# A streamed decoder layer on eight cores: two 2 MB weight units become one 4 MB transfer for most blocks of the second MLP matrix

## Chip, cores, metric

One Trainium2 chip, all 8 cores, one launch. Each core computes 64 of the 512 tokens and reads every weight itself, from its own copy. The metric is the device time in microseconds of the slowest core; lower is better.

## The reference, cut to what matters

With DEPTH = 1 only layer 0 runs: a conformer convolution mixer and a squared-ReLU MLP, both pre-normed and modulated by projections of the vector c, all in float32.

```python
mod = silu(c) @ ada_w + ada_b                     # 2048 -> 6 * 2048
sh1, sc1, g1, sh2, sc2, g2 = split(mod, 6)
h = rms_norm(x, norm1_g) * (1 + sc1) + sh1
y = conformer_conv(h, ...)                        # 2048 -> 4096, GLU, conv of width 31, LayerNorm, silu, 2048 -> 2048
x = x + g1 * y
h = rms_norm(x, norm2_g) * (1 + sc2) + sh2
x = x + g2 * (square(relu(h @ mlp_w1)) @ mlp_w2)  # 2048 -> 8192 -> 2048
out = rms_norm(x, final_g)
```

The change is in how `mlp_w2` (8192 x 2048) is read and multiplied. A sum over the 8192 inner channels may take them in any order, as long as the hidden values and the rows of `mlp_w2` are matched.

## The kernel before

All weights are laid out by the host as one array `stream` of 136 units, each 128 rows of 16 KB (2.097 MB, `UNIT` = 4096 floats a row), in the order in which the kernel uses them (`stream_order`, L68). SyncE (SP) sends them one after the other into `raw`, a ring of `SLOTS` = 7 slots of 16 KB in each of the 128 partitions. Before it issues unit n it waits until unit n - 7 has been used (`wait_used`, L221), and it issues in order, so one late slot holds back all that follow. `dealt` (L53) deals a unit's rows over the partitions: partition 4c + d takes row 32d + c, so that four neighbouring partitions read rows 512 KB apart, and the next four begin 16 KB further on.

The kinds of units:

- "ada": two rows of the modulation's projections, used by DVE as products with silu(c) (L623).
- "in" and "out": the mixer's two matrices, used by PE straight from `raw`.
- "up" and "down": the MLP's two matrices, `mlp_w1` and `mlp_w2`, in 16 blocks j of 512 inner channels. Each block has two "up" and two "down" units. The order is up 0, up 1, down 0, up 2, down 1, and so on, then up 14, up 15, down 13, down 14, down 15.
- The last 8 units are "ada" again (for g2); they come in pieces of 1 MB and less (`TAIL`, L98, issued in L247).

An MLP unit is used in two pieces of 2048 columns (`PIECES`, L107). For each piece ACT rounds it to float32r (`whi`, L431), DVE takes the rest (`wlo`, L732), and PE multiplies both with the stationary high and low parts of the activations (L258). The slot is free once DVE has made the second piece's `wlo`. There are 3 buffers for `whi` and for `wlo`.

Between "up" and "down" of a block, the hidden sums lie in PSUM with the tokens in the partitions. ACT copies them to `hid_rows` (`copy_hidden`, L532), in the order that the dealt rows of "down" need (`dealt_columns`, L58); PE turns them four times 128 columns (`turn_hidden`, L371), ACT applies the relu (L543) and makes the high half of the square (L547), DVE makes the square (L753) and the low half (L758). This happens three to five pieces after the block's last "up" piece, fixed by `copy_before` and `high_before` (L550). The copy of block j must be over before PE begins "up" of block j + 2 (L388).

Of the kernel before, what the change touches and what calls it, by code (L numbers as in the profile page):

```python
# [23 lines left out]
ACT = mybir.ActivationFunctionType  # L24

P = 128
# [12 lines left out]
UNIT = 8 * N  # L39
ADA_PER_UNIT = UNIT // D  # L40
SLOTS = 7
# [3 lines left out]
HB = FF // N  # L45
# [4 lines left out]
GROUPS = 32  # L50


def dealt(rows):  # L53

    return rows.rearrange("(d c) n -> c d n", c=GROUPS)


def dealt_columns(row):  # L58

    return row.rearrange("t (i d c) -> t i c d", i=HC, c=GROUPS)  # L60


def in_order(row):

    return row.rearrange("t (i c d) -> t i c d", i=HC, c=GROUPS)


def stream_order():  # L68

    units = [("ada", (SC1 + k, SH1 + k)) for k in range(KC)]  # L70
    for b in range(IN_BLOCKS):
        units += [("in", b, 0), ("in", b, 1), ("ada", (G1 + 2 * b, G1 + 2 * b + 1))]
    k = 0
    for u, n in enumerate(ADA_BEFORE_OUT):
        units += [("ada", (SC2 + k + i, SH2 + k + i)) for i in range(n)] + [("out", u)]
        k += n
    for j in range(HB):
        units += [("up", j, 0), ("up", j, 1)]
        if 0 < j < HB - 2:
            units += [("down", j - 1, 0), ("down", j - 1, 1)]  # L80

    units += [("down", j, half) for j in range(HB - 3, HB) for half in range(2)]

    return units + [("ada", (G2 + k, G2 + k + 1)) for k in range(0, KC, ADA_PER_UNIT)]


UNITS = stream_order()
NU = len(UNITS)


TAIL_UNITS = KC // ADA_PER_UNIT
# [16 lines left out]
UP_LAST = {UNITS[u][1]: p for p, (u, _) in enumerate(PIECES) if UNITS[u][0] == "up"}  # L108

HID_AFTER = [4] * (HB - 1) + [7]  # L110

PARAMS = [("ada_b", 6 * KC), ("norm1_g", KC), ("norm2_g", KC), ("final_g", KC), ("b_in", 2 * KC), ("b_dw", KC),
          ("ln_g", KC), ("ln_b", KC), ("b_out", KC), ("w_dw", KC * TAPS), ("mask", HALO)]
# [6 lines left out]
def trunk_kernel(nc, x, c, par, stream, out):  # L120
    with ExitStack() as ctx:
        def sb(name, shape, dt=F32, scope=ctx):
            return scope.enter_context(nc.sbuf_tensor(name, shape, dt, align_bytes=64))

        def sem(name):
            return ctx.enter_context(nc.semaphore(name))


        raw = sb("raw", [P, SLOTS, UNIT])
        with ExitStack() as early:  # L130
            xh = sb("xh", [P, KC, TH], scope=early)
            h = sb("h", [P, KC, TH], scope=early)
            u = sb("u", [P, KC, TH], scope=early)
# [17 lines left out]
        hid_rows = sb("hid_rows", [P, 2, N])  # L151
# [12 lines left out]
        ps = ctx.enter_context(nc.psum_tensor("ps", [P, 8, N], F32))  # L164
# [4 lines left out]
        UP_BANK, HID_TURN, FIN_TURN, FIN_BANK = (4, 5), (6, 7), (6, 7, 4, 5), 0  # L169
# [14 lines left out]

        c_in, x_in, par_in, out_done = sem("c_in"), sem("x_in"), sem("par_in"), sem("out_done")
        raw_in = [sem(f"raw_in{i}") for i in range(SLOTS)]
        tail_in = [sem(f"tail_in{i}") for i in range(len(TAIL))]
        ones_set, ident_clear, ident_set, fold_set = sem("ones_set"), sem("ident_clear"), sem("ident_set"), sem("fold_set")
        c_spread, cs_ready, warm = sem("c_spread"), sem("cs_ready"), sem("warm")
# [13 lines left out]
        hid_copied, hid_turned, relu_done = sem("hid_copied"), sem("hid_turned"), sem("relu_done")  # L203
# [8 lines left out]
        def slot(unit):  # L212
            return raw[:, unit % SLOTS, :]

        def wait_unit(eng, unit):
            eng.wait_ge(raw_in[unit % SLOTS], 16 * (unit // SLOTS + 1))

        def index_of(kind, unit):
            return sum(UNITS[i][0] in kind for i in range(unit))

        def wait_used(eng, unit):  # L221

            kind = UNITS[unit][0]
            if kind == "ada":
                eng.wait_ge(ada_used, ADA_PER_UNIT * (index_of(("ada",), unit) + 1))
            elif kind in ("in", "out"):
                eng.wait_ge(f32_used, index_of(("in", "out"), unit) + 1)
            else:
                eng.wait_ge(wlo_done, max(p for p, q in enumerate(PIECES) if q[0] == unit) + 1)
# [8 lines left out]
        @block.sync  # L238
        def _(sp):
            for unit in range(NU):  # L240
                if unit >= SLOTS:
                    wait_used(sp, unit - SLOTS)
                if unit < NU - TAIL_UNITS:
                    sp.dma_start(slot(unit), dealt(stream[unit])).then_inc(raw_in[unit % SLOTS], 16)
                for i, (_, _, of, at, _, n) in enumerate(TAIL):
                    if of == unit:
                        sp.dma_start(slot(unit)[:, at:at + n], dealt(stream[unit][:, at:at + n])  # L247
                                     ).then_inc(tail_in[i], 16)
            for i, (a, b) in enumerate(STORES):
                sp.wait_ge(out_ready, i + 1)  # L250
                sp.dma_start(dealt(out[:, a * T:b * T]), normed[:, a:b, :].rearrange("p k t -> p (k t)")
                             ).then_inc(out_done, 16)
            sp.wait_ge(out_done, 16 * len(STORES))

        @block.tensor
        def _(pe):
# [40 lines left out]
            for b in range(IN_BLOCKS):  # L297
                if b >= 2:
                    pe.wait_ge(rows_ready, b - 1)
                for k in range(KC):  # L300
                    unit = unit_at["in", b, k // 8]
                    if k % 8 == 0:
                        wait_unit(pe, unit)
                    if b == 0:
                        pe.wait_ge(h_ready, k + 1)
                    last = mm(ps[0:TH, IN_BANK[b % 2], :], h[:, k, :], slot(unit)[:, k % 8 * N:(k % 8 + 1) * N],
                              k == 0, k == KC - 1)
                    if k % 8 == 7:
                        last.then_inc(f32_used, 1)
                    if k == 3 and b >= 1:  # L310
                        turn_in(b - 1)
                    if k == 11 and b >= 2:
                        ln_sums(b - 2)
# [18 lines left out]
            for q in range(ROW_UNITS):  # L332
                wait_unit(pe, unit_at["out", q])
                for kk in range(2):
                    k = 2 * q + kk
                    pe.wait_ge(z_ready, k + 1)
                    for n in range(NB):
                        lo = (kk * NB + n) * N
                        last = mm(ps[0:T, n, :], z[:, k, :], slot(unit_at["out", q])[:, lo:lo + N], k == 0)
                last.then_inc(f32_used, 1)  # L340
# [75 lines left out]
        def _(act):  # L416
# [20 lines left out]
            for n in range(NB):  # L437
                ins = act.activation(cs[:, n * N:(n + 1) * N], ps[:, n, :], ACT.Silu)
# [25 lines left out]
            def copy_rows(b):  # L464
                act.wait_ge(f32_used, 2 * b + 2)
                if b >= 2:
                    act.wait_ge(in_turned, b - 1)
                act.activation(in_order(rows[0:TH, b % 2, :]), dealt_columns(ps[0:TH, IN_BANK[b % 2], :]), ACT.Copy).then_inc(rows_ready, 1)  # L468
# [35 lines left out]
            for n in range(NB):  # L504
                act.wait_ge(f32_used, 2 * IN_BLOCKS + ROW_UNITS + n + 1)
                if n >= 2:
                    act.wait_ge(y_turned, n - 1)
                act.activation(in_order(rows[0:T, n % 2, :]), dealt_columns(ps[0:T, n, :]), ACT.Copy).then_inc(y_rows, 1)  # L508
                if n >= 1:
                    act.wait_ge(x1_done, HC * n)  # L510
                    if n >= 3:
                        act.wait_ge(x1_summed, n - 2)
                    act.activation(square[:, (n - 1) % 2, :], x1[:, HC * (n - 1):HC * n, :].rearrange("p k t -> p (k t)"),
                                   ACT.Square).then_inc(x1_sq, 1)
# [17 lines left out]
            def copy_hidden(j):  # L532
                act.wait_ge(piece_used, UP_LAST[j] + 1)
                if j >= 2:
                    act.wait_ge(hid_turned, j - 1)
                act.activation(in_order(hid_rows[:, j % 2, :]), dealt_columns(ps[:, UP_BANK[j % 2], :]), ACT.Copy).then_inc(hid_copied, 1)

            def hidden_hi(j):
                act.wait_ge(hid_turned, j + 1)
# [10 lines left out]
            copy_before = {q + 3: j for j, q in UP_LAST.items()}  # L550
            high_before = {q + HID_AFTER[j]: j for j, q in UP_LAST.items()}
            for p in range(WS, len(PIECES)):
# [54 lines left out]
        def _(dve):  # L607
# [152 lines left out]

            square_before = {q + HID_AFTER[j]: j for j, q in UP_LAST.items()}
            low_before = {q + HID_AFTER[j] + 1: j for j, q in UP_LAST.items()}
            for p in range(WS, len(PIECES)):
# [17 lines left out]
            def tail_product(t, column):  # L781
                _, _, unit, at, lo, n = TAIL[t]
                dve.wait_ge(tail_in[t], 16)
                product(column, slot(unit)[:, at:at + n], n, lo)
# [92 lines left out]
```

## Time and profile before

| | |
|---|---|
| median of 3 runs | 854.55 us (854.47 to 856.18) |
| the profiled execution: its time | 855.22 us |
| its span, slowest core (core 4) | 853.4 us |
| spans of the 8 cores | 848.5 to 853.4 us |
| busy: PE, DVE, ACT | 541.7, 642.5, 327.2 us |
| read from memory, one core | 286.38 MB |
| DMA packets | 22350 |
| granted TensorE clock, mean of a core | 0.896 to 0.913 |

How to read it: the page is of one execution on its slowest core. DMA is the mean busy share of the core's 16 DMA engines, GB/s what they moved. The chain of waits is followed back from the last instruction to what released it each time. An issue's time to landing runs from SP's instruction to the last of its 16 engines' signals, so it holds the time that the transfer stood behind others in the queue.

### The profile page before, as it was taken

What the parts mean: (1) busy time and instruction counts of PE and PEld (TensorE: products, weight loads), DVE (VectorE), ACT (ScalarE), POOL (GpSimd) and SP (SyncE); (2) the same over time, 40 slices, a digit from 0 to 9 for tenths busy, and PEclk for the clock granted to TensorE, in tenths of its full rate; (3) what the DMA queues carried; (4) which work ended last, traced back from release to release, by engine and by line L of the source; (5) the groups of instructions that cost most, each with busy time, mean ns of one, the idle gap of its engine ahead of it and who ended that gap; (6) DMA issues with size and microseconds to landing.
All of it is one profiled execution on the core that took longest, in us unless ns stands there. A gap on an engine that the chain in (4) does not pass through costs nothing.

```text
span 853.4 us, 5450 instructions; the slowest of 8 cores (848.5 to 853.4 us)
## 1 busy us (share of the span) xinstructions
PE 541.7 (63%) x1800; PEld 306.7 (36%) x1800; DVE 642.5 (75%) x980; ACT 327.2 (38%) x373; POOL 0.7 (0%) x6
## 2 busy tenths in 40 slices
PE   4200068798983544467778888787777778777722
PEld 2100023333431111113456665554454455555511
DVE  0796725989999995445388888777777777877797
ACT  2221100000001400000367877667666666676422
POOL 0000000000000000000000000000000000000000
PEclk9999999999996577769789999999999998999955
DMA  8999999999999999999999999999999999999994
GB/s 269 342 343 349 341 345 337 341 348 339 346 340 338 343 349 345 347 342 343 347 339 347 347 337 346 335 348 344 347 343 347 345 342 342 349 344 342 343 327 158
DMA packets 22350, 287.26 MB, mean 337 GB/s; under 512 B 2481, under 2 KB 3121, under 8 KB 4401
## 3 DMA queue, kind: packets, MB, share of 16 engines
q1 hardware_dynamic: 22032, 285.75, 97.3%
q10 hardware_dynamic: 290, 1.17, 0.5%
q8 instruction: 14, 0.23, 0.1%
q14 instruction: 14, 0.11, 0.0%
HBM read 286.38 MB, written 0.52 MB: 336 GB/s over the span
## 4 chain that ended last, share of the span: by engine, by line
DMA 57%; DVE 26%; PE 7%; ACT 4%; SPq 3%; issue 2%; ACTq 0%; DVEq 0%
DMA raw<-stream 55%; DVE wlo L732 10%; DVE raw L623 8%; PE ps L258 7%; DVE conv L670 6%; ACT whi L431 3%; SPq L247 3%; DMA xh<-x 2%; ACT relu L543 0%; DVE h L746 0%; DVE conv L667 0%; DVE hid L758 0%; DVE u L654 0%; DVE normed L740 0%; DVE h L643 0%
## 5 line engine op out<-in xcount | busy, mean ns | idle before, releaser
L732 DVE TENSOR_TENSOR wlo<-raw,whi 128x2048 fp32r<-128x2048 f32 x128 | 288.1, 2289 | 74.0 <-ACT whi L431 73.6
L431 ACT ACTIVATE whi<-raw 128x2048 fp32r<-128x2048 f32 x128 | 239.4, 1906 | 87.8 <-DMA raw<-stream 83.1
L623 DVE SCALAR_TENSOR_TENSOR raw<-raw,cs 128x2048 f32<-128x2048 f32 (+2 forms) x102 | 216.3, 2162 | 57.9 <-DMA raw<-stream 57.9
L258 PE MATMUL ps<-raw,h 128*94 128x512 f32 x256 | 120.3, 622 | 108.0 <-DMA raw<-stream 108.0
L258 PE MATMUL ps<-raw,z 128*64 128x512 f32 x128 | 73.4, 731 | 54.0 <-DMA raw<-stream 47.4
L258 PEld LDWEIGHTS ps<-raw,h 128*94 128x94 f32 x256 | 41.8, 169 | 175.3 <-issue 166.3
L258 PE MATMUL ps<-wlo,hid 128*128 128x512 f32 x256 | 79.4, 433 | 37.1 <-DVE wlo L732 35.5
L670 DVE SCALAR_TENSOR_TENSOR conv<-u,pr,conv 128x64 f32<-128x64 f32 x480 | 94.7, 279 | 0.0
L258 PE MATMUL ps<-wlo,h 128*128 128x512 f32 x256 | 77.9, 427 | 23.2 <-DVE wlo L732 20.7
L258 PE MATMUL ps<-whi,h 128*128 128x512 f32 x256 | 74.4, 414 | 12.9 <-DVE h L746 6.7
L258 PE MATMUL ps<-whi,hid 128*128 128x512 f32 x256 | 74.1, 412 | 10.8 <-ACT whi L431 10.8
L258 PEld LDWEIGHTS ps<-wlo,hid 128*128 128x128 f32 x256 | 45.7, 196 | 69.0 <-DVE wlo L732 62.2
L258 PEld LDWEIGHTS ps<-wlo,h 128*128 128x128 f32 x256 | 45.6, 195 | 53.8 <-DVE wlo L732 46.7
L258 PEld LDWEIGHTS ps<-whi,h 128*128 128x128 f32 x256 | 49.6, 199 | 29.4 <-ACT whi L431 11.2
L258 PEld LDWEIGHTS ps<-raw,z 128*64 128x64 f32 x128 | 20.1, 167 | 102.6 <-issue 52.4
L258 PEld LDWEIGHTS ps<-whi,hid 128*128 128x128 f32 x256 | 46.6, 193 | 27.7 <-ACT whi L431 11.0
L508 ACT ACTIVATE rows<-ps 64x512 f32<-64x512 f32 x4 | 2.4, 591 | 116.9 <-PE ps L258 116.9
L468 ACT ACTIVATE rows<-ps 94x512 f32<-94x512 f32 x8 | 4.7, 593 | 85.4 <-PE ps L258 85.4
L455 ACT ACTIVATE modb<-mod,b1p,pr 128x1 f32<-128x1 f32 x16 | 6.2, 387 | 69.7 <-DVE raw L623 69.7
L258 PE MATMUL ps<-conv,ones 128*128 128x94 f32 (+1 forms) x64 | 13.0, 369 | 26.7 <-ACT conv L481 18.0
L258 PE MATMUL ps<-relu,ones 128*128 128x64 f32 x32 | 10.7, 437 | 28.2 <-ACT relu L564 28.2
L475 ACT ACTIVATE gate<-ps,pr 128x94 f32<-128x94 f32 x16 | 4.6, 336 | 52.7 <-PE ps L258 52.7
(77 smaller groups left out, 244.0 us busy)
## 6 DMA issues: line engine op xcount, KB each, us to landing
raw<-stream SPq DMA_DIRECT2D x128, 2048.0 KB, 34.9
raw<-stream SPq DMA_DIRECT2D x12, 1024.0 KB, 33.3
raw<-stream SPq DMA_DIRECT2D x7, 512.0 KB, 28.5
xh<-x ACTq DMA_DIRECT2D x1, 752.0 KB, 15.7
out<-normed SPq DMA_DIRECT2D x2, 192.0 KB, 2.3
pr<-par ACTq DMA_DIRECT2D x1, 383.0 KB, 23.5
raw<-stream SPq DMA_DIRECT2D x1, 256.0 KB, 19.9
raw<-stream SPq DMA_DIRECT2D x2, 128.0 KB, 16.4
```

Of the source, the lines that this page charges most:

```text
L247: sp.dma_start(slot(unit)[:, at:at + n], dealt(stream[unit][:, at:at + n])).then_inc(tail_in[i], 16)
L258: return pe.matmul(to, stationary, moving, start=first, stop=last, skip_group_check=True)
L431: act.activation(whi[:, p % WS, :], slot(unit)[:, lo:lo + PIECE], ACT.Copy).then_inc(whi_done, 1)
L455: act.activation(modb[:, SC1 + k:SC1 + k + 1], mod[:, SC1 + k:SC1 + k + 1], ACT.Identity, scale=col("norm1_g", k), bias=b1p[:, k:k + 1]).t ...
L468: act.activation(in_order(rows[0:TH, b % 2, :]), dealt_columns(ps[0:TH, IN_BANK[b % 2], :]), ACT.Copy).then_inc(rows_ready, 1)
L475: ins = act.activation(gate[:, b % 2, i, :], turned(TURN_BANK[b % 2], 4, TH)[:, 2 + i, :], ACT.Sigmoid, bias=col("b_in", KC + 2 * b + i))
L508: act.activation(in_order(rows[0:T, n % 2, :]), dealt_columns(ps[0:T, n, :]), ACT.Copy).then_inc(y_rows, 1)
L623: dve.scalar_tensor_tensor(source, source, 1.0, cs[:, at:at + n], ALU.mult, ALU.mult, accum_out=mod[:, column:column + 1]).then_inc(ada_us ...
L670: ins = dve.scalar_tensor_tensor(acc, src, tap, acc, ALU.mult, ALU.add)
L732: dve.tensor_tensor(wlo[:, p % WS, :], slot(unit)[:, lo:lo + PIECE], whi[:, p % WS, :].bitcast(F32), ALU.subtract).then_inc(wlo_done, 1)
```

## The change

`stream` is laid out as before. For a block of `mlp_w2` the kernel now takes the two units of the block as one array of 256 rows of 16 KB and reads two neighbouring rows as one of 32 KB (`"u (r j) n -> (u r) (j n)", j=2`), dealt over the partitions as before: partition 4c + d takes the 32 KB row 32d + c, so four neighbouring partitions read rows 1 MB apart, and the next four begin 32 KB further on.

- For twelve blocks (0, 1, 3 to 8, 10 to 13) both slots are filled by one transfer of 4 MB with rows of 32 KB. SP waits for both slots first. These transfers have four semaphores of their own.
- For the other four (2 and 9, whose two slots are the ring's last and first, and 14 and 15) two transfers of 2 MB remain, each of which takes one half of each 32 KB row.
- A slot now holds other inner channels, so `copy_hidden` orders the hidden values to match. A single instruction cannot do that, so it takes four, each of 128 columns.

```diff
+def hidden_columns(row, j, m):
+    return row.rearrange("t (a m b c j) -> t m j c a b", a=2, m=2, b=2, c=GROUPS)[:, m, j]
+
+def hidden_chunk(row, i):
+    return row[:, i * P:(i + 1) * P].rearrange("t (c a b) -> t c a b", a=2, b=2)
...
+WIDE = [u for u in range(NU) if UNITS[u][0] == "down" and UNITS[u][1] < HB - 2 and UNITS[u][2] == 0 and u % SLOTS < SLOTS - 1]
+WIDE_SEMS = 4
+
+def wide_of(unit):
+    return next((w for w, u in enumerate(WIDE) if unit in (u, u + 1)), None)
...
         def wait_unit(eng, unit):
-            eng.wait_ge(raw_in[unit % SLOTS], 16 * (unit // SLOTS + 1))
+            w = wide_of(unit)
+            if w is None:
+                eng.wait_ge(raw_in[unit % SLOTS], 16 * sum(wide_of(u) is None for u in range(unit % SLOTS, unit + 1, SLOTS)))
+            else:
+                eng.wait_ge(wide_in[w % WIDE_SEMS], 16 * (w // WIDE_SEMS + 1))
...
                 if unit >= SLOTS:
                     wait_used(sp, unit - SLOTS)
-                if unit < NU - TAIL_UNITS:
+                if UNITS[unit][0] == "down":
+                    first = unit - UNITS[unit][2]
+                    pair = dealt(stream[first:first + 2].rearrange("u (r j) n -> (u r) (j n)", j=2))
+                    if unit in WIDE:
+                        wait_used(sp, unit + 1 - SLOTS)
+                        w, at = wide_of(unit), unit % SLOTS
+                        sp.dma_start(raw[:, at:at + 2, :].rearrange("p s n -> p (s n)"), pair
+                                     ).then_inc(wide_in[w % WIDE_SEMS], 16)
+                    elif wide_of(unit) is None:
+                        lo = UNITS[unit][2] * UNIT
+                        sp.dma_start(slot(unit), pair[:, :, lo:lo + UNIT]).then_inc(raw_in[unit % SLOTS], 16)
+                elif unit < NU - TAIL_UNITS:
                     sp.dma_start(slot(unit), dealt(stream[unit])).then_inc(raw_in[unit % SLOTS], 16)
...
-                act.activation(in_order(hid_rows[:, j % 2, :]), dealt_columns(ps[:, UP_BANK[j % 2], :]), ACT.Copy).then_inc(hid_copied, 1)
+                for row in range(2):
+                    for m in range(2):
+                        ins = act.activation(hidden_chunk(hid_rows[:, j % 2, :], 2 * row + m),
+                                             hidden_columns(ps[:, UP_BANK[j % 2], :], row, m), ACT.Copy)
+                ins.then_inc(hid_copied, 1)
```

On SP, the whole stream was 128 equal issues of 128 rows x 4096 floats. The first rows of SP's order before, up to the first pieces of the tail:

```order
L244 DMA raw<-stream 128x1x4096 x128
L247 DMA raw<-stream 128x1x2048 x12
```

and of the change, from the start of the program to the middle of the MLP:

```order
L279 DMA raw<-stream 128x1x4096 x68
L273 DMA raw<-stream 128x1x8192
L279 DMA raw<-stream 128x1x4096 x2
L273 DMA raw<-stream 128x1x8192
L279 DMA raw<-stream 128x1x4096 x2
L277 DMA raw<-stream 128x1x4096 x2
L279 DMA raw<-stream 128x1x4096 x2
L273 DMA raw<-stream 128x1x8192
```

The first 68 issues are the same. Then each row of L273 is a wide pair (blocks 0, 1, 3), the two of L277 are block 2's two halves, and the L279 rows between are "up" units; no transfer has changed its place among the others.

On ACT, in the MLP, block 1's hidden copy before:

```order
L431 ACTIVATE whi<-raw 128x2048 x3
L536 ACTIVATE hid_rows<-ps 128x512
L431 ACTIVATE whi<-raw 128x2048
L543 ACTIVATE relu<-ps 128x256
L547 ACTIVATE hid<-relu 128x4x64
```

and of the change:

```order
L466 ACTIVATE whi<-raw 128x2048 x3
L573 ACTIVATE hid_rows<-ps 128x128 x4
L466 ACTIVATE whi<-raw 128x2048
L582 ACTIVATE relu<-ps 128x256
L586 ACTIVATE hid<-relu 128x4x64
```

The copy stands where it stood and is four instructions of a quarter of the columns; nothing else on ACT moved. PE and DVE have the same instructions in the same order.

## Rows read from the trace of the kernel before

**Rows 1.** The page: DMA in 40 slices, and the chain that ended last by engine.

```profile
DMA  8999999999999999999999999999999999999994
GB/s 269 342 343 349 341 345 337 341 348 339 346 340 338 343 349 345 347 342 343 347 339 347 347 337 346 335 348 344 347 343 347 345 342 342 349 344 342 343 327 158
...
DMA 57%; DVE 26%; PE 7%; ACT 4%; SPq 3%; issue 2%; ACTq 0%; DVEq 0%
```

**Rows 2.** Busy time by stretch; last three columns: TensorE's clock, DMA share, GB/s.

```profile
core 1: us, PE busy (x) PEld busy (x) DVE busy (x) ACT busy (x) POOL busy (x), PEclk, DMA share, GB/s
...
798.00:818.00 20.00, 9.55 (x54) 7.46 (x52) 18.80 (x22) 6.60 (x23) 0.00 (x0) 0.78 1.00 348
...
core 3: us, PE busy (x) PEld busy (x) DVE busy (x) ACT busy (x) POOL busy (x), PEclk, DMA share, GB/s
...
798.00:818.00 20.00, 9.79 (x54) 7.78 (x54) 19.20 (x20) 6.17 (x21) 0.00 (x0) 0.80 0.99 342
...
core 4: us, PE busy (x) PEld busy (x) DVE busy (x) ACT busy (x) POOL busy (x), PEclk, DMA share, GB/s
30.00:400.00 370.00, 196.14 (x486) 74.89 (x487) 286.60 (x703) 39.30 (x106) 0.00 (x0) 0.88 1.00 343
420.00:790.00 370.00, 289.18 (x1116) 195.47 (x1116) 295.94 (x189) 255.78 (x190) 0.00 (x0) 0.97 1.00 344
798.00:818.00 20.00, 11.56 (x56) 9.07 (x54) 18.29 (x19) 6.66 (x18) 0.00 (x0) 0.72 1.00 344
```

**Rows 3.** DMA issues: count, KB each, median us to landing; and the first of the 1 MB pieces.

```profile
raw<-stream SPq DMA_DIRECT2D x128, 2048.0 KB, 34.9
raw<-stream SPq DMA_DIRECT2D x12, 1024.0 KB, 33.3
...
766.51 1.18 SPq L247 DMA_DIRECT2D raw<-stream  x2
```

**Rows 4.** Single issues, each as timeline row (start, us) and, for two, with its landing.

```profile
285.48 0.54 SPq L244 DMA_DIRECT2D raw<-stream  x1
raw<-stream SPq DMA_DIRECT2D x1, 2048.0 KB, 20.9
...
295.73 0.53 SPq L244 DMA_DIRECT2D raw<-stream  x1
...
428.27 0.54 SPq L244 DMA_DIRECT2D raw<-stream  x1
raw<-stream SPq DMA_DIRECT2D x1, 2048.0 KB, 24.2
...
442.64 0.54 SPq L244 DMA_DIRECT2D raw<-stream  x1
```

**Rows 5.** Busy time by stretch, core 4: two neighbouring stretches of the MLP.

```profile
480.00:500.00 20.00, 17.26 (x71) 12.12 (x72) 18.46 (x10) 15.60 (x12) 0.00 (x0) 1.00 1.00 333
500.00:520.00 20.00, 17.17 (x71) 11.73 (x70) 18.20 (x10) 15.59 (x11) 0.00 (x0) 1.00 1.01 350
```

**Rows 6.** Busy time by stretch, core 4: after the late issue at 295.73 us.

```profile
300.00:310.00 10.00, 3.57 (x5) 1.08 (x6) 10.00 (x11) 0.00 (x0) 0.00 (x0) 0.59 1.00 342
```

**Rows 7.** The chain that ended last, in order of time: start us, us, what.

```profile
478.04 0.40 ACT relu L543
...
498.73 0.40 ACT relu L543
...
556.45 1.92 ACT whi L431
...
605.90 1.92 ACT whi L431
```

**Rows 8.** Timeline of DVE in the tail (in brackets: idle before, and its releaser).

```profile
826.43 2.29 DVE L623 SCALAR_TENSOR_TENSOR raw<-raw,cs 128x2048 f32<-128x2048 f32 x1 [0.97 <-DMA raw<-stream]
```

**Rows 9.** ACT's groups by form: busy us, mean ns of one, idle before.

```profile
L536 ACT ACTIVATE hid_rows<-ps 128x512 f32<-128x512 f32 x16 | 9.3, 582 | 1.6 <-PE ps L258 1.6
...
L481 ACT ACTIVATE conv<-conv 128x128 f32<-128x128 f32 x8 | 2.5, 308 | 16.3 <-DVE conv L670 16.3
```

More of the change, by code:

```diff
@@ L186, in trunk_kernel @@
         raw_in = [sem(f"raw_in{i}") for i in range(SLOTS)]
+        wide_in = [sem(f"wide_in{i}") for i in range(WIDE_SEMS)]
         tail_in = [sem(f"tail_in{i}") for i in range(len(TAIL))]
```

## The prediction

> **What bounds the kernel now.** I read the page first. Its line of DMA activity and its line of GB/s stand level from the second slice to the last but one: the 16 DMA engines are at 9 tenths or more throughout and the core receives 337 to 349 GB/s, whatever stage runs [rows 1]. The chain that ended last is 57% DMA. The busy shares of DVE and PE therefore say little; the question is whether the queue of transfers ever has a hole.
>
> The view by stretches says that it has none. Before the MLP (30 to 400 us) the DMA share is 1.00 at 343 GB/s on core 4, in the MLP (420 to 790 us) 1.00 at 344, although PE, DVE and ACT do quite different work in the two [rows 2]. So the time is bytes over rate: 287 MB at about 344 GB/s, plus a start and an end. A change to this kernel counts for what it does to that rate, or if it makes a hole in the queue.
>
> **What the change does to the stream.** It alters the reads of the second MLP matrix: 16 blocks of 2 units of 2.097 MB, 67.1 MB in all, or 195.1 us at 344 GB/s. Of these, 12 blocks (50.3 MB, 146.3 us) come as 4 MB transfers with rows of 32 KB; the other 4 keep two transfers with rows of 16 KB, but each row now starts 32 KB after its neighbour, since it is one half of a 32 KB row. Bytes stay the same. 12 transfers fewer are issued, each of which took SP 0.54 us [rows 4]; SP does nothing else, and its queue is far ahead, so that is worth 0.
>
> Is there a cost per transfer or per row that becomes smaller? A gap between transfers would show as a DMA share below 1.00, and there is none [rows 2]. For the length of a row the trace has a test of its own: the last units come as 12 transfers of 1 MB with rows of 8 KB [rows 3], the first two of them issued at 766.51 us and the next microsecond, and landing some 33 us later, from about 799 us on. From 798 to 818 us core 4 receives 344 GB/s, the same as with rows of 16 KB; core 1 has 348 and core 3 342 [rows 2]. Halving the rows cost nothing that can be seen, so I take the gain of doubling them as 0. Bounds: two neighbouring stretches of 20 us, with the same kind of transfers, read 333 and 350 GB/s [rows 5]. These are noise of the reading, but the widest that the trace has for full queues. At 350 the 67.1 MB take 191.7 us (3.4 less); at 333 they take 201.5 us (6.4 more). I keep both ends for the range; 0 is the value taken, since the test with the other row length lies there.
>
> The queue shows no idle share in which a fixed cost could hide [rows 2]. The Trainium skill ("DMA: Bandwidth & Descriptors", section Bandwidth) gives 341 GB/s for transfers of 1 MB and 425 GB/s for 16 MB, with about 2 us of fixed cost per transfer; by it 12 saved transfers would be an estimate of 24 us. It measures transfers of one core alone, and the level rate of this trace, with the next transfers always queued, speaks against carrying it over.
>
> **Waits that the change adds.** A wide transfer waits for two slots in place of one, and its first half can be used only when all of it has landed, about one unit later. The spacing of landings is 2.097 MB over 344 GB/s, 6.1 us.
>
> First the queue. SP waits in order, so what matters is how much is still to land when the wide issue goes out. The tightest place is the catch-up after the MLP begins. The second half of block 1 was issued at 442.64 us; the transfer before the pair, issued at 428.27 us, took 24.2 us and so landed at 452.5 us [rows 4]. The wide issue, which needs the same slot as that second half, goes out with 9.8 us of queue ahead of it. The trace has a nearly equal case: the issue at 295.73 us found 10.7 us ahead (the one before it was issued at 285.48 and took 20.9 us), and the stretch behind it ran at 1.00 and 342 GB/s [rows 4, 6]. So no hole: cost 0. If the engines did run dry, one hole is bounded by the 6.1 us of a unit.
>
> Then the late landing. While the MLP catches up, the chain passes the same point (ACT's relu) at 478.04 and 498.73 us: 20.7 us for a block of four units, 5.2 us a unit [rows 7]. Once it has caught up, the DMA sets the pace: landings seen by ACT at 556.45 and 605.90 us are two blocks apart, 24.7 us each. Work has 4.0 us to spare in a block. With wide transfers both units of a pair land at T; they are done at T + 10.4, the two units of the next "up" block at T + 20.7, and the next wide transfer lands at T + 24.6. The delay is made up within each block and never adds up; slots come free up to 5 or 6 us later than now, against a queue that normally takes 34.9 us from issue to landing [rows 3]. At the end of the MLP block 13 is the last wide one; six units from its landing take 31.2 us where now the last would end at 24.5 + 5.2 = 29.7, 1.5 us late at most. DVE then has the modulation's products, and runs them back to back until it waits 0.97 us for a transfer at 826 us [rows 8]: from there on it has time to spare and the delay is gone before the last transfers. Cost 0.
>
> **ACT's copies.** Each of 16 copies from PSUM of 128x512 (582 ns) becomes four of 128x128. The nearest row of that size, from SBUF, is 308 ns [rows 9]: 4 x 0.31 = 1.23 us, 0.65 more each, 10.4 us of ACT in all. Bounds: four for the price of one (0), and four at 582 ns (1.75 more each). The copy feeds the turn of the hidden units and so sits on the MLP's own path, but that path has the 4.0 us a block; 0.65 leaves 3.3, 1.75 still leaves 2.2. In the catch-up, where there is no cover of this kind, it puts off each slot's release by at most 0.65 us a block, while the queue ahead grows by 4 us a block. Cost 0; were the cover gone, it would be the whole 10.4 us.
>
> **Sum:** 0 + 0 + 0. The profiled execution took 855.22 us (span 853.4), 0.7 above the median of 854.55; the forecast is made against the median: 854.5 us.
>
> **The rivals.**
> *A, the rows move faster.* If longer rows raise the rate towards the best stretch, 350 GB/s, the gain is up to 3.4 us: 851.1 us. For it: all engines are busy with rows, and twice the length halves the number of their starts. Against it: rows of 8 KB were no slower than rows of 16 KB. Chance 0.21.
> *B, the new places of the reads clash (the other side).* The rows that neighbouring groups of partitions fetch at a time now start 32 KB apart instead of 16, and the rows that follow each other within a group of four partitions 1 MB apart instead of 512 KB. If the memory answers that pattern less evenly, the rate falls in all 16 "down" blocks, the four narrow ones too. At 333 GB/s it gives 861.0 us; it decides from 341 GB/s downwards (195.1 becomes 196.8 us, 1.7 more). Against it: the reads at 512 KB distance run at the full 344 now. For it: nothing in the trace has had this pattern. Chance 0.18. The Trainium skill (same page, "Latency and other measured facts") has a rule that speaks against this change: row pitches of large powers of two are slow, 207 GB/s at 512 KiB and 164 at 2 MiB. An estimate by its ratio would put the "down" reads at some 0.8 to 0.9 of the rate, 20 to 50 us more. This trace does not show that fall at 512 KB, so I leave B at rows' prices.
> *C, a hole in the queue.* The wide issue at the start of the MLP comes too late for the fastest DMA engines, which run ahead of the slowest. One unit's time is 6.1 us: 860.7 us. It decides once the queue ahead is less than the lead of the fastest engines; the case at 295.73 us says that 10.7 us is enough. Chance 0.08.
> *D, rows are cut.* If a 32 KB row is carried as two of 16 KB, the change does less than it says and the time is as forecast, 854.5 us; chance 0.05.
>
> **How the numbers follow.** The forecast proper has 0.48 and D 0.05: together 0.53 for within 0.2%, which is 1.7 us and about what a measurement of this kernel can tell from no change. A gives faster 0.21; B and C give slower 0.26. The time is the likeliest case, 854.5 us. The range reaches to the ends of A and B, 851.0 to 861.0 us. Left out are a fall of the rate by more than 3%, a sum of B and C, and a gain beyond the best stretch, together less than 0.2.
>
> **What would show it.** Right: 12 issues of 4096 KB, about 1,500 packets fewer, DMA share 1.00 and 343 to 346 GB/s from 420 to 790 us, an unchanged rate before it, copies of some 0.3 us each, ACT's waits for the stream at double length once per wide block (up to 6 us), and no slice of the rate below those of now. Wrong: a rate in the MLP different from that before the MLP by over 1% (A or B), packets of 16 KB (D), or a DMA share below 0.97 between 440 and 520 us (C).

## The result, and the profile after

The change takes 857.64 us (median of 10 runs) beside 855.09 us for the kernel before (10 runs): ratio 1.0035, 95% interval 1.0025 to 1.0046, so 2.1 to 3.9 us slower. The time lies inside the range that was forecast, but the forecast was no change.

The page of the kernel after, on its slowest core, core 3 (first row: its span; then as [rows 1], with the count of packets between):

```profile
span 857.3 us, 5510 instructions; the slowest of 8 cores (851.8 to 857.3 us)
...
DMA  8999999999999999999999999999999999999994
GB/s 266 344 341 345 343 349 336 338 340 331 346 334 342 337 348 342 349 342 346 344 340 339 345 343 345 341 336 341 340 334 348 338 345 341 339 345 342 346 333 161
DMA packets 20622, 287.26 MB, mean 335 GB/s; under 512 B 2289, under 2 KB 2929, under 8 KB 4209
...
DMA 51%; DVE 30%; PE 10%; ACT 5%; issue 3%; SPq 1%; ACTq 0%; DVEq 0%
```

The engines of the DMA are as busy as before and packets are 1,728 fewer (22350 before): 1536 for the rows that were joined and 192 for the signals of 12 transfers. So the rows of 32 KB are carried whole. Busy time by stretch on core 4, the core of [rows 2]:

```profile
core 4: us, PE busy (x) PEld busy (x) DVE busy (x) ACT busy (x) POOL busy (x), PEclk, DMA share, GB/s
30.00:400.00 370.00, 212.41 (x486) 80.88 (x487) 286.22 (x703) 39.19 (x106) 0.00 (x0) 0.84 1.00 344
420.00:790.00 370.00, 297.49 (x1104) 211.06 (x1105) 289.24 (x182) 253.78 (x232) 0.00 (x0) 0.89 1.00 342
```

This is where the time went. In the stretch of the MLP core 4 had 344 GB/s before and has 342 now; core 3, the slowest, went from 344 to 341. The mean of the eight cores' rows of this view is 343.9 GB/s from 30 to 400 us in both kernels, but from 420 to 790 us it is 342.3 after and 344.5 before: 0.65% less, or 2.4 us of those 370. The share stays at 1.00: no engine stands idle, each just takes longer for its bytes. DMA issues after (as [rows 3]):

```profile
raw<-stream SPq DMA_DIRECT2D x104, 2048.0 KB, 32.5
raw<-stream SPq DMA_DIRECT2D x12, 4096.0 KB, 30.2
```

ACT's copies, by form (as [rows 9]), and the waits for the stream on core 3 (us in total, times, longest us), after:

```profile
L573 ACT ACTIVATE hid_rows<-ps 128x128 f32<-128x128 f32 x64 | 12.3, 276 | 1.4 <-PE ps L293 1.3
```

```profile
ACT whi L466 <- DMA raw<-stream: 51.3, 13, 8.3
```

and the same wait in the kernel before, on core 4 (core 4 of the kernel after has 39.6 us in 11 waits, the longest 8.4):

```profile
ACT whi L431 <- DMA raw<-stream: 83.1, 44, 2.9
```

Four copies take 12.3 / 16 = 0.77 us where one took 0.58. The waits are fewer and longer, up to 8.3 us where two units land at once, and in sum shorter. Whether the waits or the copies cost time is asked of e2_timing and e3_act4 below.

### The profile page after: what moved, and what is told of

It is laid out like the page before. It is cut to its first block, busy times and chain, and to the rows that moved or that the text cites. A ratio compares the mean times of both kernels' runs of the same rounds, so it can differ in the third digit from the quotient of the medians.

```text
span 857.3 us, 5510 instructions; the slowest of 8 cores (851.8 to 857.3 us)
## 1 busy us (share of the span) xinstructions
PE 547.9 (64%) x1800; PEld 320.4 (37%) x1800; DVE 640.8 (75%) x980; ACT 329.0 (38%) x421; POOL 0.7 (0%) x6
## 4 chain that ended last, share of the span: by engine, by line
DMA 51%; DVE 30%; PE 10%; ACT 5%; issue 3%; SPq 1%; ACTq 0%; DVEq 0%
DMA raw<-stream 49%; DVE wlo L771 11%; PE ps L293 10%; DVE raw L662 9%; DVE conv L709 7%; ACT whi L466 4%; DMA xh<-x 2%; SPq L282 1%; DVE hid L797 0%; ACT relu L582 0%; DVE conv L706 0%; DVE u L693 0%; DVE h L785 0%; DVE normed L779 0%; DVE h L682 0%
## 5 line engine op out<-in xcount | busy, mean ns | idle before, releaser
L293 PE MATMUL ps<-raw,h 128*94 128x512 f32 x256 | 124.8, 641 | 104.1 <-DMA raw<-stream 104.1
L293 PE MATMUL ps<-raw,z 128*64 128x512 f32 x128 | 69.5, 698 | 55.8 <-DMA raw<-stream 49.2
L293 PE MATMUL ps<-whi,hid 128*128 128x512 f32 x256 | 80.8, 441 | 37.1 <-ACT whi L466 37.0
L293 PE MATMUL ps<-wlo,hid 128*128 128x512 f32 x256 | 86.7, 467 | 25.2 <-DVE wlo L771 24.1
L293 PE MATMUL ps<-wlo,h 128*128 128x512 f32 x256 | 75.9, 419 | 9.3 <-DVE wlo L771 6.8
L293 PEld LDWEIGHTS ps<-wlo,hid 128*128 128x128 f32 x256 | 52.7, 220 | 53.8 <-DVE wlo L771 44.1
L293 PEld LDWEIGHTS ps<-whi,hid 128*128 128x128 f32 x256 | 50.3, 209 | 56.4 <-issue 29.4
L293 PEld LDWEIGHTS ps<-whi,h 128*128 128x128 f32 x256 | 51.4, 203 | 23.9 <-issue 7.0
L293 PEld LDWEIGHTS ps<-conv,ones 128*128 128x128 f32 x64 | 12.0, 269 | 34.1 <-ACT conv L516 20.0
```

The costliest lines, as they stand in the source:

```text
L293: return pe.matmul(to, stationary, moving, start=first, stop=last, skip_group_check=True)
```

## The experiments

All kernels below ran beside the kernel before, on five chips: e1 to e4 on one, e5 to e8, e9 to e12, e13 to e16, and e17 and e18 on the others. Chips differ in level (before: 857 to 868 us, 855 in the result above), so each is read by its ratio to the runs of before on its own chip. e4_up_too, e6_long_all and e7_place_all do the same amount of work with other pairs of numbers, so their outputs are not those of the layer.

| kernel | what differs from before | ratio | 95% interval |
|---|---|---|---|
| e1_narrow | 16 blocks in half rows, 32 KB apart; four copies | 1.0008 | 0.9989 to 1.0027 |
| e2_timing | two-slot wait and late landing alone | 1.0003 | 0.9985 to 1.0021 |
| e3_act4 | four copies alone | 0.9997 | 0.9979 to 1.0015 |
| e4_up_too | the change, with 26 wide transfers | 1.0038 | 1.0023 to 1.0053 |
| e5_after_again | the change | 1.0028 | 1.0018 to 1.0038 |
| e6_long_all | 47 wide transfers | 1.0169 | 1.0152 to 1.0186 |
| e7_place_all | the same 47 pairs in half rows | 0.9973 | 0.9964 to 0.9982 |
| e8_8kb_rows | 128 units in rows of 8 KB | 1.0082 | 1.0069 to 1.0095 |
| e9_wide_only | the 12 wide transfers alone | 1.0033 | 1.0022 to 1.0045 |
| e10_wide_as_halves | each of them as two of 64 partitions | 1.1522 | 1.1494 to 1.1550 |
| e11_side2 | all units in rows of 16 KB, 32 KB apart | 0.9966 | 0.9951 to 0.9980 |
| e12_side4 | the same, 64 KB apart | 0.9950 | 0.9936 to 0.9964 |
| e13_plain_2mb | 12 pairs undealt, 2 MB, rows of 16 KB | 1.0020 | 1.0001 to 1.0039 |
| e14_plain_4mb | the same, 4 MB | 1.0010 | 0.9995 to 1.0025 |
| e15_plain_32kb | the same, 4 MB, rows of 32 KB | 1.0004 | 0.9991 to 1.0018 |
| e16_wide_64kb | 12 wide, dealt, 64 KB apart | 1.0017 | 1.0000 to 1.0034 |
| e17_wide_128kb | 12 wide, dealt, 128 KB apart | 1.0015 | 0.9999 to 1.0030 |
| e18_side8 | all units in rows of 16 KB, 128 KB apart | 0.9983 | 0.9970 to 0.9996 |

**One part at a time.** My first theory was rival B, the places of the reads, against the length of the rows, the timing and the copies.

```diff
 # e1_narrow, from the change
-WIDE = [u for u in range(NU) if UNITS[u][0] == "down" and ... and u % SLOTS < SLOTS - 1]
+WIDE = []
```

> The change with no wide transfer: all 16 blocks of the second MLP matrix come as two 2 MB transfers with rows of 16 KB, each a half of a 32 KB row, so their starts lie 32 KB and 1 MB apart; ACT's four copies stay. Theory rows (reads in pieces of 32 KB move more slowly by themselves): within 0.1% of before, 854 to 856 us, 344 to 345 GB/s from 420 to 790 us. Theory places (reads that start 32 KB and 1 MB apart clash): all 67 MB are hit where the change hits 50 with long rows, so at least the change's loss, +3 us or more, 858 us, and 342 GB/s. Theory timing (waiting for two slots, late landing): as before. Theory copies (ACT's three extra instructions a block): +3 us.

```diff
 # e2_timing, from the change; reads and the copy are those of before
-    sp.dma_start(raw[:, at:at + 2, :].rearrange("p s n -> p (s n)"), pair).then_inc(wide_in[w % WIDE_SEMS], 16)
+    sp.dma_start(slot(unit), dealt(stream[unit])).then_inc(wide_in[w % WIDE_SEMS], 16)
+    sp.dma_start(slot(unit + 1), dealt(stream[unit + 1])).then_inc(late_in[w % WIDE_SEMS], 16)
...
+    eng.wait_ge(late_in[w % WIDE_SEMS], 16 * (w // WIDE_SEMS + 1))
```

> Before's reads and before's single copy, with the change's timing alone: for the same twelve blocks SP waits for both slots and then issues both 2 MB transfers back to back, and the engines wait for both to land before they use either. Theory rows and theory places: as before, 854 to 856 us and 344 to 345 GB/s in the MLP. Theory timing: the change's loss, +3 us, 858 us, with the rate in the MLP down to 342 GB/s.

```diff
 # e3_act4, from before
+for i in range(HC):
+    ins = act.activation(in_order(hid_rows[:, j % 2, :])[:, i], dealt_columns(ps[:, UP_BANK[j % 2], :])[:, i], ACT.Copy)
```

> Before, with each of the 16 copies of the hidden sums as four instructions of 128 columns. Theory copies: +3 us. All other theories: as before, 854 to 856 us; ACT busy for some 2 to 10 us more.

```diff
 # e4_up_too, from the change
-WIDE = [u for u in range(NU) if UNITS[u][0] == "down" and UNITS[u][1] < HB - 2 ...]
+WIDE = [u for u in range(NU) if UNITS[u][0] in ("up", "down") and (UNITS[u][0] == "up" or UNITS[u][1] < HB - 2) ...]
...
-                if UNITS[unit][0] == "down":
+                if UNITS[unit][0] in ("up", "down"):
```

> The change with the pairs of the first MLP matrix read as 4 MB transfers with rows of 32 KB too, 26 wide transfers (109 MB) in place of 12 (50 MB). The first matrix's rows then land in other places than the multiplication takes them from, so its products are of other pairs of numbers; the work is the same. Theory rows: the loss grows with the bytes in long rows, 26/12 of 3 us, 861 to 863 us, and the rate in the MLP falls to 339 to 341 GB/s. Theory places: the same or somewhat more. Theory timing: more still, if the queue gets short, with a DMA share below 1. Theory copies: as the change, 858 us.

None of the first three is told from before. Their intervals reach 0.15 to 0.27% up, so by themselves they leave room for a part of the loss, but not for the 0.35% that was measured. The places theory had asked of e1_narrow at least the change's whole loss. e4_up_too is slower, though not by the 0.7% or so that 26/12 of the change's loss would be: its interval ends at 0.53%. This chip's runs scatter over 865 to 873 us, so the next kernels take a larger dose.

**A larger dose.**

```diff
 # e6_long_all and e7_place_all: pairs of any kind, before the MLP too
+PAIRED = [n for first in (SLOTS, 56) for n in range(first, 44 if first < 56 else NU - TAIL_UNITS)]
+WIDE = [u for u in PAIRED if u % SLOTS in (0, 2, 4) and u + 1 in PAIRED]
 # e7_place_all sends each pair as two transfers of 2 MB
+sp.dma_start(slot(unit), pair[:, :, lo:lo + UNIT]).then_inc(raw_in[unit % SLOTS], 16)
 # e8_8kb_rows, from before
+for lo in (0, UNIT // 2):
+    sp.dma_start(slot(unit)[:, lo:lo + UNIT // 2], dealt(stream[unit])[:, :, lo:lo + UNIT // 2]).then_inc(raw_in[unit % SLOTS], 16)
```

> The change itself, on the chip and beside the runs of the next three. Theory rows and theory places both: slower than before by 0.3 to 0.4%, about 3 us; the rate from 420 to 790 us 0.4 to 0.6% below the one from 30 to 400 us.

> Before, with 47 pairs of neighbouring units of any kind (197 MB, before the MLP too) as 4 MB transfers with rows of 32 KB; before's single copy. The numbers land in other places than the engines take them from, so the outputs are of other products; the work is the same. Theory rows, loss by bytes (3 us for 50 MB): +12 us, and the rate from 30 to 400 us falls by 1 to 1.5% as well. Theory places: the same as the next kernel gives, and no more. A theory in which something of the MLP makes the loss (two engines' waits, PE's work beside it): no loss from 30 to 400 us, +3 to 4 us in all.

> The same 47 pairs as two 2 MB transfers each, every one a half of the 32 KB rows: reads of 16 KB whose starts lie 32 KB and 1 MB apart, no wide transfer, timing as before. The numbers land in other places, so the outputs are of other products. Theory rows: as before, within 0.1%. Theory places: +8 to 12 us, and lower rates in both halves of the program. Should both have a part (the earlier kernel with narrow halves had 0.2% less rate in the MLP), +1 to 4 us.

> Before, with each of the 128 units of 2 MB as two transfers of 1 MB with rows of 8 KB. Theory rows, if shorter is steadily faster: 1 to 1.5% more rate, 5 to 10 us less. Theory rows, if only what is longer than 16 KB costs: as before. Theory places: as before, since the places are the same.

Busy time by stretch on the slowest core of e5_after_again, then of e6_long_all (its first stretch, its MLP and a short stretch), of e7_place_all and of e8_8kb_rows (its MLP alone):

```profile
30.00:400.00 370.00, 199.41 (x485) 76.18 (x486) 286.41 (x703) 39.28 (x106) 0.00 (x0) 0.87 1.00 343
420.00:790.00 370.00, 295.48 (x1088) 212.08 (x1089) 286.01 (x179) 249.95 (x232) 0.00 (x0) 0.88 1.00 339
```

```profile
30.00:400.00 370.00, 190.21 (x463) 72.34 (x464) 281.39 (x695) 39.29 (x106) 0.00 (x0) 0.88 0.99 335
420.00:790.00 370.00, 299.40 (x1105) 213.53 (x1104) 280.53 (x189) 243.78 (x184) 0.00 (x0) 0.88 1.00 336
...
300.00:315.00 15.00, 15.00 (x32) 4.32 (x30) 14.90 (x17) 6.01 (x16) 0.00 (x0) 0.90 0.74 265
```

```profile
30.00:400.00 370.00, 197.22 (x488) 75.11 (x488) 287.69 (x703) 39.89 (x108) 0.00 (x0) 0.88 1.00 344
420.00:790.00 370.00, 289.80 (x1120) 196.79 (x1121) 295.82 (x185) 256.03 (x190) 0.00 (x0) 0.97 1.00 344
```

```profile
420.00:790.00 370.00, 285.35 (x1106) 193.62 (x1106) 290.61 (x185) 250.90 (x187) 0.00 (x0) 0.96 1.00 340
```

The change alone leaves the first stretch at 343; with wide transfers there too it falls to 335. So nothing of the MLP is needed for the loss. Of the 14.5 us of e6_long_all (1.69% of 857.2), about 4 are a hole on its slowest core: from 300 to 315 us the share is 0.74, and 0.26 x 15 is 3.9 us (on the other cores it is 0.75 to 0.97). That is rival C, in a place where the queue is short already [rows 4]; that the two-slot wait makes it run dry is the likely reading. The other 10.6 us over 197 MB are 2.7 us for 50 MB, the size of the change's loss. The loss is not even over the cores: in the MLP core 3 of e6_long_all receives 334 GB/s, but cores 4 and 5 receive 342 and 343.

e7_place_all has the same places without the long rows, the 4 MB transfers and the two-slot wait, and is 0.27% faster than before. The places theory fell here, with its sign reversed. And e8_8kb_rows, with rows half as long as before's, is 0.82% slower, where the prediction's own test had seen nothing. It also has twice as many transfers of half the size, and no kernel here parts the two.

**The wide transfers alone, and a version that gains.**

```diff
 # e9_wide_only, from the change (the one copy of before and plain 2 MB reads elsewhere)
+for n in WIDE:
+    stream[n:n + 2] = np.concatenate(list(stream[n:n + 2]), axis=1).reshape(2, P, UNIT)
 # e10_wide_as_halves, from e9_wide_only
+for q in (0, 1):
+    sp.dma_start(raw[64 * q:64 * q + 64, at:at + 2, :].rearrange("p s n -> p (s n)"), pair[16 * q:16 * q + 16])...
 # e11_side2, e12_side4 and e18_side8, from before: SIDE = 2, 4, 8
+first, lo = unit // SIDE * SIDE, unit % SIDE * UNIT
+wide = dealt(stream[first:first + SIDE].rearrange("u (r j) n -> (u r) (j n)", j=SIDE))
-sp.dma_start(slot(unit), dealt(stream[unit])).then_inc(raw_in[unit % SLOTS], 16)
+sp.dma_start(slot(unit), wide[:, :, lo:lo + UNIT]).then_inc(raw_in[unit % SLOTS], 16)
...
+for n in range(0, NU - TAIL_UNITS, SIDE):
+    stream[n:n + SIDE] = np.concatenate(list(stream[n:n + SIDE]), axis=1).reshape(SIDE, P, UNIT)
```

> The change's twelve wide transfers alone: the host lays the two units of each such pair side by side, so that the single copy of before and the plain 16 KB reads of the other four blocks stay. Theory rows: the whole loss is here, +2.5 to 4 us, and the rate from 420 to 790 us is 0.4 to 0.7% below the one from 30 to 400 us. If the narrow halves or the copies carry a part, less than the change's 0.3%.

> As the kernel before this one in the list, with each 4 MB transfer sent as two of 2 MB, of 64 partitions each; rows stay 32 KB. Theory rows (the length of a row costs): +2.5 to 4 us again. Theory size (a 4 MB transfer costs, whatever its rows): as before, 0. The spread of the engines within a transfer may change, since each half is dealt to the 16 engines anew.

> No wide transfer at all. The host lays each two neighbouring units of all 128 side by side, and every 2 MB transfer takes rows of 16 KB that start 32 KB and 1 MB apart. This is the pattern that was 0.27% faster in the kernel with 47 such pairs, now with right outputs. Theory places helps: -2.5 to -4 us. If that gain was chance: 0 within 0.1%.

> The same with four units side by side: rows of 16 KB that start 64 KB and 2 MB apart. If the distance of the starts is what helps: -3 to -6 us. If large distances clash at some point, the rate falls in both halves of the program and the time is over before's, by up to tens of us.

> No wide transfer; eight units side by side, rows of 16 KB that start 128 KB and 4 MB apart, in the dealt order. After -0.34% with two and -0.50% with four: -0.4 to -0.6% if further distance neither helps nor hurts; slower than before if distances of 4 MB clash.

e9_wide_only has the whole loss: 1.0033. Busy time by stretch, its slowest core:

```profile
30.00:400.00 370.00, 191.11 (x462) 72.30 (x463) 284.12 (x696) 39.29 (x106) 0.00 (x0) 0.88 1.00 338
420.00:790.00 370.00, 289.63 (x1083) 204.52 (x1083) 280.14 (x185) 244.01 (x185) 0.00 (x0) 0.89 1.00 336
```

e10_wide_as_halves was to part size from rows and can't: sent as two transfers of 64 partitions each, the same rows of 32 KB cost 132 us more, which hides any effect of the size. Its slowest core in the MLP:

```profile
420.00:790.00 370.00, 230.38 (x819) 161.64 (x817) 212.40 (x147) 181.90 (x141) 0.00 (x0) 0.81 0.97 257
```

The Trainium skill ("DMA: Bandwidth & Descriptors", Rules for kernel authors) advises against two transfers to disjoint halves of the partitions, since both use all the engines and gain nothing. Here it was worse than no gain: the engines are nearly as busy as before (0.97) and bring 257 GB/s. Why is open.

Busy time by stretch on the slowest core of e12_side4:

```profile
30.00:400.00 370.00, 206.67 (x468) 77.10 (x469) 283.49 (x696) 39.18 (x106) 0.00 (x0) 0.84 1.00 340
420.00:790.00 370.00, 288.36 (x1106) 198.24 (x1106) 290.43 (x185) 251.08 (x188) 0.00 (x0) 0.95 1.00 341
```

With e11_side2 and e12_side4 the rate is higher with nothing but the host's layout and the source addresses changed: the first stretch has 340 GB/s, beside 338 in e9_wide_only above, which reads there as the kernel before does, on the same chip. Against before on its own chip e12_side4 takes 4.3 us less (863.01 beside 867.35), and beats both kernels of this study. With 128 KB (e18_side8, on another chip) two thirds of that gain are gone.

**Size, length or distance.**

```diff
 # e13 to e15: the host puts the rows of the 24 units in the order of the partitions
+placed = [P // 4 * d + c for c in range(GROUPS) for d in range(4)]
+stream[n] = stream[n][placed]
 # e13_plain_2mb
+sp.dma_start(slot(unit), dealt(stream[unit]) if wide_of(unit) is None else stream[unit])...
 # e14_plain_4mb
+pair = stream[first:first + 2].rearrange("u p n -> p u n")
 # e15_plain_32kb (units side by side, as in e9_wide_only)
+pair = stream[first:first + 2].rearrange("u (r j) n -> (u r) (j n)", j=2)
 # e16_wide_64kb (e17_wide_128kb: 8 units, j=8); the host puts the 24 units first in memory
+pair = dealt(stream[four:four + 4].rearrange("u (r j) n -> (u r) (j n)", j=4))[:, :, lo:lo + 2 * UNIT]
```

> The first of three kernels that part the size of a transfer from the length of its rows, for the twelve pairs of units that the change makes wide. The host writes the rows of these 24 units in the order of the partitions, so that partition p takes row p: two transfers of 2 MB, rows of 16 KB, before's timing. It tells what the order of the rows is worth by itself: 0 to 4 us either way; the next two are read against it.

> The same rows of 16 KB in the order of the partitions, two for each partition in one transfer of 4 MB, with the change's timing. Theory size (a 4 MB transfer costs): +2.5 to 4 us against the kernel with plain 2 MB transfers. Theory rows (32 KB in one piece costs): within 1 us of it.

> The same in rows of 32 KB, one for each partition, one transfer of 4 MB. Theory rows: +2.5 to 4 us against the kernel with plain 4 MB transfers of 16 KB rows. Theory size: the same time as that kernel.

> The change's twelve transfers of 4 MB with rows of 32 KB and the single copy, the host laying two such pairs side by side: the starts lie 64 KB and 2 MB apart, where rows of 16 KB gained by lying further apart. Theory rows: +2.5 to 4 us as with 32 KB. If what costs is that rows of 32 KB lie 32 KB apart, without a gap between them: less than +1 us.

> The change's twelve transfers of 4 MB with rows of 32 KB in the dealt order and the single copy, four such pairs side by side: the starts of one transfer lie 128 KB and 4 MB apart, where the kernel with plain 32 KB rows also has 128 KB between the first rows of neighbouring groups of four partitions. Theory gaps (the loss comes from rows that abut, 0.33% at 32 KB, 0.17% at 64 KB): within 0.1% of before. Theory dealt order (long rows that jump by a MB or more within a group of partitions cost): +0.2 to 0.4% again.

Busy time by stretch on the slowest core of e15_plain_32kb:

```profile
30.00:400.00 370.00, 201.46 (x462) 74.94 (x463) 283.92 (x696) 39.18 (x106) 0.00 (x0) 0.85 1.00 338
420.00:790.00 370.00, 311.35 (x1091) 231.45 (x1091) 280.87 (x185) 245.14 (x185) 0.00 (x0) 0.76 1.00 339
```

The MLP's rate does not fall here. In the order of the partitions transfers of 4 MB are cleared (1.0010, not above the 1.0020 of the 2 MB ones). And rows of 32 KB by themselves are cleared as well: 1.0004, with an upper end (1.0018) below the lower end of e9_wide_only (1.0022), which differs from it only in the order of the rows, but ran on another chip. So it is not the length by itself, as I had held from e6_long_all on, but the wide transfers in the dealt order. One thing is not parted: in the dealt order rows of 32 KB came only in transfers of 4 MB, and 4 MB only with rows of 32 KB, so whether the length or the size does it there is not shown. The order has a price of its own too, perhaps: with rows of 16 KB and 2 MB (e13_plain_2mb) the order of the partitions is 0.20% slower than the dealt one, with an interval from 0.01 to 0.39%. Widening the distances to 64 and 128 KB leaves 0.17 and 0.15%, with intervals that touch both 0 and nearly the whole loss: it does not decide between starts that abut and jumps within a group.

## Why the prediction was wrong

- *What bounds the kernel:* held. Share 1.00 after, and time follows the rate. The level was less even than it was read: the slices of [rows 1] between the second and the last but one include 335 and 327 GB/s, not only 337 to 349.
- *"I take the gain of doubling them as 0":* this step failed. The gain was negative: 2.4 us over the stretch, 2.1 to 3.9 in the time. Its ground, that halving the rows "cost nothing that can be seen" in the tail, was a reading of one stretch of 20 us, where the same view gives 342 to 348 on different cores [rows 2] and 333 and 350 on one [rows 5]. Rows of 8 KB in transfers of 1 MB do cost: 0.82% over the whole stream, 2.8 GB/s, less than that scatter. The rows were on the page to see that the test could not tell what it was asked; and a null there says nothing of the other direction, since 2 MB with dealt rows of 16 KB turned out to be better than both its neighbours. In its place the runs showed: wide transfers in the dealt order lower the rate in the MLP from 344.5 to 342.3 GB/s, by themselves make the whole loss (e9_wide_only), and make none in the order of the partitions (e15_plain_32kb).
- *Bounds:* 333 and 350 GB/s held the result, but by luck: they are the scatter of stretches of 20 us and the size of no mechanism. The sign set for A and B, a difference of over 1% between the stretches, was too coarse as well: the MLP's rate fell 0.65%, and 0.2% of the time would have decided.
- *Waits for two slots, late landing:* held at 0 (e2_timing, 1.0003, share 1.00), to within some 0.2%. The longest wait was 8.3 us, not 6. In e6_long_all the same wait did make a hole of 3.9 us, so rival C can come true where the queue is short.
- *Copies:* cost 0 held (e3_act4, 0.9997), mis-sized as work: 0.19 us more a block, not 0.65. The four run into each other, 0.77 us together where four times 276 ns would be 1.10.
- *Rival A:* no gain. *Rival B:* half right. The time went where it said, into the rate of the MLP, though by less than it priced, and the order of the reads has a part in it. But it held the places alone to be enough, with the narrow blocks hit too, and these places with rows of 16 KB gain (e7_place_all, e11_side2). It had 0.18.
- *The pitch rule* set beside rival B was put aside because the kernel before shows no fall at 512 KB. That was no ground, since the fall that it foretold was the one from 512 KB to larger distances. The runs bear on it: starts at 64 KB and 2 MB are 0.50% faster than before's, and at 128 KB and 4 MB still 0.17%. These transfers show nothing of the fall that the Trainium skill ("DMA: Bandwidth & Descriptors", "Latency and other measured facts") lists for row pitches of 2 and 4 MiB. Its case, tiles with that pitch between all their rows, was not run here.
- *Left open:* why wide dealt transfers are slow, and which of their two sides, the row of 32 KB or the 4 MB, does it. The trace gives one time for each packet and not where in the memory it was held up. e4_up_too, with twice the bytes and no clear growth of the loss, also stays unexplained beyond its chip's scatter, and so does the uneven loss of the cores in e6_long_all.

## What to carry to other kernels

In this kernel, with all cores streaming in transfers of 2 MB and a DMA share of 1.00, fewer and longer transfers bought nothing: the order of the addresses was what was left to tune, and it was worth tenths of a per cent either way. Such an effect can't be read off a stretch of 20 us; give the pattern to the whole stream, if need be in a kernel that multiplies other pairs of numbers, and time that. Then undo length, size, place and timing one at a time: here the first theory had the sign wrong and the second, length, fell only when the order was changed beneath it.

## What the runs showed of the hardware that I had not expected

- The reads have an optimum in more than one direction. Dealt rows of 8, 16 and 32 KB, in transfers of 1, 2 and 4 MB: 0.82% slower, the reference, and (for 50 MB) 0.33% slower; dealt rows of 16 KB with starts 16, 32, 64 and 128 KB apart: 0, -0.34, -0.50, -0.17%.
- Two transfers of 64 partitions in place of one of 128, for 18% of the bytes, cost 132 us.
- With a wait for two units at once TensorE's granted clock is lower, with no loss of time. MLP stretch of e2_timing and then of e3_act4, slowest core of each:

```profile
420.00:790.00 370.00, 292.38 (x1084) 207.59 (x1083) 282.10 (x186) 245.46 (x186) 0.00 (x0) 0.88 1.00 338
```

```profile
420.00:790.00 370.00, 284.56 (x1118) 191.07 (x1116) 287.62 (x187) 251.20 (x235) 0.00 (x0) 0.98 1.00 339
```

The clock is 0.88 of full speed against 0.98. I take it that PE idles for longer at a time between pairs, as ACT does in the change (8.3 us beside 2.9), and gets the lower of its two levels for part of the work; that was not tested by itself. The times of the two kernels are 1.0003 and 0.9997 of before, since PE is not what the stream waits for.
